# RWKV-7 in a three-mixer block: token shift in the in-projection's epilogue, one preparation block, and recurrence, head norm, bonus and gate in one block that starts the out-projection's weights

## The diff under test

1. The token shift moves into the input projection. For tiles 0 to 8, ScalarE now evicts each bank twice, once as it is into `z_rw` (L1645) and once scaled by one minus mu (L1646); POOL adds the neighbours from `z_rw`; VectorE makes one operation (`mix`), scaling the sum and adding the scaled part. The first five groups' banks are freed by ScalarE. The tanh of the decay and gate inputs is made there too (`squash`). VectorE still copies the other tiles.
2. The three up-projection weights are loaded in retention, on its SP queue.
3. The rest of the preparation is one block. The square root and the reciprocal become a logarithm and an exponential with factor -0.5. The log decays are kept in a table of 65 columns per chunk, whose edge column is the negated half, and one exponential of that table gives the inclusive and the exclusive decays, read at two offsets. VectorE's order is written anew.
4. Recurrence, head norm, bonus and gate are one block. It issues the first four weight loads of `out1` on SP and rounds the first two slots on ScalarE; VectorE takes their low parts in eight pieces of 128x512, five between the steps and three behind the last. TensorE makes each step's outputs in that step, adds `rw_yl` by a matmul with the identity, and sums the bonus in step 3, from products that POOL makes (a scaling and a multiplication for each of two tiles).
5. `out1` is marked as begun.

```diff
+    def take_lo_part(self, eng, i, q):
...
+        part = eng.tensor_tensor(self.w_lo[:, i % self.SPLIT, q:q + 2, :], self.raw[:, i % self.RAW, q:q + 2, :],
+                                 self.w_hi[:, i % self.SPLIT, q:q + 2, :].bitcast(F32), ALU.subtract)
...
+            for t, n in zip(ups, ("rwkv_w_up", "rwkv_a_up")):
+                eng.dma_start(t[:, :], k.inp[n][bass.ds(l, 1), :, :, :].rearrange("a d r c -> (a d r) c"))\
+                   .then_inc(loaded, 16)
...
+    def take(self, eng, t, ps):
...
+        if t >= 2:
+            eng.wait_ge(self.mixed, t - 1)
+        eng.activation(self.z[:, t, 1:S + 1], ps, ACT.Copy).then_inc(self.evicted, 1)
+        eng.activation(self.part[:, t % 2, :], ps, ACT.Identity, scale=self.by[:, t:t + 1]).then_inc(self.scaled, 1)
...
+        eng.tensor_tensor(self.nb[:, t % 2, :], self.z[:, t, 0:S], self.z[:, t, 2:S + 2], ALU.add).then_inc(self.paired, 1)
...
+        eng.scalar_tensor_tensor(out=self.z[:, t, 1:S + 1], in0=self.nb[:, t % 2, :], scalar=self.by[:, 9 + t:10 + t],
+                                 in1=self.part[:, t % 2, :], op0=ALU.mult, op1=ALU.add).then_inc(self.mixed, 1)
...
+        eng.activation(self.z[:, 7, 1:S + 1], self.z[:, 7, 1:S + 1], ACT.Tanh).then_inc(self.squashed, 1)
...
+            eng.wait_ge(shift.scaled, s.index + 2)
+            eng.sem_inc(banks_free, 1)
...
+            if 0 < g <= last + 1:
+                for t in (2 * g - 2, 2 * g - 1):
+                    if t < 9:
+                        shift.mix(eng, t)
...
-                    for t in (7, 6, 8, 2, 3, 0, 1, 4, 5):
-                        eng.tensor_tensor(nb[:, t, :], z[:, t, 0:S], z[:, t, 2:S + 2], ALU.add).then_inc(summed2, 1)
...
-                        eng.scalar_tensor_tensor(out=nb[:, t, :], in0=nb[:, t, :], scalar=0.5, in1=mid[:, t, :],
-                                                 op0=ALU.mult, op1=ALU.subtract).then_inc(diffed, 1)
...
-                        eng.reciprocal(kn[:, t, :], kn[:, t, :]).then_inc(k_inv, 1)
...
-                        eng.tensor_tensor(Le[:, c % 2, :], L[:, c % 2, :], lw[:, c, :], ALU.subtract).then_inc(l_ex, 1)
...
+                    eng.activation(sq[:, t, :], tile(2 + t), ACT.Square, scale=kkc[:, t:t + 1]).then_inc(k_squared, 1)
...
+                    eng.activation(to, ps[i][:, :], ACT.Tanh, scale=0.5, bias=b).then_inc(w_tanh, 1)
+                eng.preload_act_table_set("natural_log_exp_and_others")
...
+                    eng.activation(kn[:, t, :], kn[:, t, :], ACT.Ln).then_inc(k_log, 1)
...
+                    eng.activation(kn[:, t, :], kn[:, t, :], ACT.Exp, scale=-0.5).then_inc(k_inv, 1)
...
+                    eng.activation(chunks(En[:, c % 2, :]), inclusive(L, c), ACT.Exp, scale=-1.0).then_inc(e_neg, 1)
+                    eng.activation(Ep[:, c % 2, :, :], L[:, c % 2, :, :], ACT.Exp).then_inc(e_pos, 1)
...
+                    eng.tensor_scalar(rho[:, c, :], chunks(Lc[:, c % 2, :])[:, :, last], 0.5, None, ALU.mult)\
+                       .then_inc(rho_done, 1)
+                    eng.tensor_scalar(edge(L, c), chunks(Lc[:, c % 2, :])[:, :, last], -0.5, None, ALU.mult)\
+                       .then_inc(l_ready, 1)
...
+                    eng.tensor_tensor(inclusive(L, c), chunks(Lc[:, c % 2, :]), ref, ALU.subtract).then_inc(l_ready, 1)
...
+                    eng.tensor_tensor(chunks(feat["A"][:, c, :]), chunks(kk[:, t, :]), exclusive(Ep, c), ALU.mult)\
+                       .then_inc(f_done, 1)
...
+                decays(0)
...
+                decays(1)
...
+                    eng.scalar_tensor_tensor(out=kk[:, t, :], in0=tile(2 + t), scalar=kkc[:, t:t + 1], in1=kn[:, t, :],
+                                             op0=ALU.mult, op1=ALU.mult).then_inc(k_done, 1)
+                affine(0)
+                affine(1)
+                eng.wait_ge(k_done, 2)
+                features(0)
+                decays(2)
+                affine(2)
+                affine(3)
+                features(1)
+                decays(3)
+                features(2)
+                features(3)
...
-        norm_features(nc, k, ph, f"rwn{l}", yl[:, :, :], [([0], HD), ([1], HD)], k.sum64, k.eps[:, 1:2],
-                      cols("rwkv_ln_g", 2), yl[:, :, :], bias=cols("rwkv_ln_b", 2))
...
+            for i in range(base, min(base + Ring.AHEAD + Ring.RAW, ring.run_end[base])):
+                ring.load(eng, i)
...
+                eng.tensor_scalar(rk[:, t, :], z[:, t, 1:S + 1], r_k[:, t:t + 1], None, ALU.mult).then_inc(rk_scaled, 1)
...
+            for i in range(base, base + Ring.AHEAD):
+                ring.round_hi(eng, i)
...
+                eng.activation(sq[:, t, :], py[t][:, :], ACT.Square).then_inc(squared, 1)
...
+                for _ in range((0, 0, 0, 1, 2, 2, 3)[i]):
+                    ring.take_lo_part(eng, *parts.pop(0))
...
-                eng.tensor_tensor(yl[:, t, :], py[t][:, :], yl[:, t, :], ALU.add).then_inc(y_done, 1)
...
+                eng.tensor_tensor(o[:, t, :], rk[:, t, :], extra[:, t, :], ALU.add)
...
+                eng.matmul(py[t][:, :], k.ident, yl[:, t, :], start=True, stop=False)
...
+                if i == 3:
+                    for t in (0, 1):
+                        eng.wait_ge(rk_done, t + 1)
+                        eng.matmul(pb[t][:, :], k.sum64, rk[:, t, :], start=True, stop=True).then_inc(rk_summed, 1)
...
-            k.ring.add_run(run, run[0] is f1[0])
+            k.ring.add_run(run, run[0] is f1[0] or run[0] in out1)
```

585 lines of the change are left out of this document (308 added, 277 removed).

## The program it belongs to

```python
def centred_shift(t, mu):
    prev = jnp.pad(t[:, :-1], ((0, 0), (1, 0), (0, 0)))
    nxt = jnp.pad(t[:, 1:], ((0, 0), (0, 1), (0, 0)))
    return t + mu * (0.5 * (prev + nxt) - t)

def rwkv7_mixer(z, mu, w0, w_up, a0, a_up, g_up, k_k, k_a, r_k, ln_g, ln_b):
    z = centred_shift(z, mu)
    r, k, v, g_lo, w_lo, a_lo = split_cols(z, [...])
    w_raw = w0 + jnp.einsum('bsdr,drc->bsdc', jnp.tanh(w_lo), w_up)
    decay = jnp.exp(-jnp.exp(-jax.nn.softplus(-w_raw) - 0.5))
    a = jax.nn.sigmoid(a0 + jnp.einsum('bsdr,drc->bsdc', a_lo, a_up))
    g = jax.nn.sigmoid(g_lo) @ g_up
    kk = k * k_k
    kk = kk / jnp.maximum(jnp.linalg.norm(kk, axis=-1, keepdims=True), 1e-12)
    k_mod = k * (1.0 + (a - 1.0) * k_a)
    def step(state, inp):
        w_t, kk_t, kka_t, k_t, v_t, r_t = inp
        sk = jnp.einsum('dbhvk,dbhk->dbhv', state, kk_t)
        new = (state * w_t[..., None, :] - sk[..., :, None] * kka_t[..., None, :]
               + v_t[..., :, None] * k_t[..., None, :])
        ...
    y = head_norm(y, RWKV_LN_EPS) * ln_g + ln_b
    bonus = jnp.sum(rh * kh * r_k, axis=-1, keepdims=True) * vh
    return (y + bonus) * g
```

## Where the time went without the edit

| | |
|---|---|
| median of 3 runs | 4063.92 us (4063.86 to 4067.2) |
| profiled execution, own time | 4060.8 us |
| its span in the trace | 4059.1 us |
| TensorE (PE) busy | 3622.0 us, 89% |
| VectorE (DVE) busy | 1894.8 us, 47% |
| ScalarE (ACT) busy | 1171.6 us, 29% |
| GpSimd (POOL) busy | 617.6 us, 15% |

### One profiled run, no edit

One profiled execution on the slowest core, in us unless ns is written; L12 is line 12 of the kernel. 1 busy time (PEld: TensorE's weight loads), 2 busy tenths in 40 slices (PEclk: granted clock), 3 DMA queues, 4 the chain that ended last, 5 costly groups with the idle time before them and its releaser, 6 DMA issues. The chain is left out here.

```text
span 4059.1 us, 51824 instructions
## 1 busy us (share of the span) xinstructions
PE 3622.0 (89%) x21972; PEld 2834.3 (70%) x21972; DVE 1894.8 (47%) x2580; ACT 1171.6 (29%) x1581; POOL 617.6 (15%) x416
## 2 busy tenths in 40 slices
PE   7999999387999999999838799998679999769999
PEld 6888763285888788876328588866558887547887
DVE  5766425744454566642674433343443334354332
ACT  3222215223222322222522322230443222153222
POOL 4211000320202121100042021200002210002112
PEclk9999999698999999999969899999689999779999
DMA  6565210002443456431000223221023332012321
GB/s 195 170 198 172 89 53 1 5 4 84 134 141 118 125 163 187 149 95 43 1 5 4 89 88 109 85 87 33 2 94 104 97 100 83 3 52 85 102 94 63
DMA packets 443674, 355.88 MB, mean 88 GB/s; under 512 B 15478, under 2 KB 440500, under 8 KB 443444
## 3 DMA queue, kind: packets, MB, share of 16 engines
q1 hardware_dynamic: 443444, 352.57, 27.6%
HBM read 350.43 MB, written 2.10 MB: 87 GB/s over the span
## 5 line engine op out<-in xcount | busy, mean ns | idle before, releaser
L560 DVE TENSOR_TENSOR ring_wlo<-ring_raw,ring_whi 128x2048 fp32r<-128x2048 f32 (+3 forms) x278 | 594.5, 2139 | 277.0 <-ACT ring_whi L551 244.6
L551 ACT ACTIVATE ring_whi<-ring_raw 128x2048 fp32r<-128x2048 f32 (+3 forms) x278 | 490.6, 1767 | 766.0 <-PE f_ps L845 254.0
L843 PE MATMUL f_ps<-act_hi,ring_whi 128*128 128x512 f32 x1280 | 502.7, 393 | 3.3 <-DVEq L974 3.3
L845 PE MATMUL f_ps<-act_hi,ring_wlo 128*128 128x512 f32 x1280 | 498.8, 390 | 0.0
L844 PE MATMUL f_ps<-act_lo,ring_whi 128*128 128x512 f32 x1280 | 498.4, 389 | 0.0
L933 POOL TENSOR_TENSOR f_glo<-f_v,f_ghi 128x512 fp32r<-128x512 f32 x88 | 237.8, 2702 | 1083.8 <-ACT f_ghi L925 1083.8
L843 PEld LDWEIGHTS f_ps<-act_hi,ring_whi 128*128 128x128 f32 x1280 | 240.4, 188 | 53.7 <-DVEq L974 5.0
L843 PE MATMUL f_ps<-f_ghi,ring_whi 128*128 128x512 f32 x704 | 277.5, 394 | 0.0
L845 PEld LDWEIGHTS f_ps<-act_hi,ring_wlo 128*128 128x128 f32 x1280 | 240.3, 188 | 51.1
L844 PEld LDWEIGHTS f_ps<-act_lo,ring_whi 128*128 128x128 f32 x1280 | 240.5, 188 | 49.1
L845 PE MATMUL f_ps<-f_ghi,ring_wlo 128*128 128x512 f32 x704 | 274.5, 390 | 0.0
(11 more groups left out here) (520 smaller groups left out, 6277.3 us busy)
## 6 DMA issues: line engine op xcount, KB each, us to landing
ring_raw<-in_w_ff_in SPq DMA_DIRECT2D x176, 512.0 KB, 4.8
f_ada_raw<-in_w_ada SPq DMA_DIRECT2D x128, 512.0 KB, 5.5
ring_raw<-in_w_mlp SPq DMA_DIRECT2D x64, 1024.0 KB, 5.1
ring_raw<-in_w_in SPq DMA_DIRECT2D x42, 1024.0 KB, 5.1
ring_raw<-in_w_ff_out SPq DMA_DIRECT2D x32, 768.0 KB, 4.6
ring_raw<-in_w_ff_out SPq DMA_DIRECT2D x32, 640.0 KB, 4.3
ring_raw<-in_w_out SPq DMA_DIRECT2D x16, 1024.0 KB, 5.1
ada_raw<-in_w_ada SPq DMA_DIRECT2D x16, 512.0 KB, 7.6
```

The costliest lines, as they stand in the source:

```text
L551: eng.activation(self.w_hi[:, i % self.SPLIT, 0:s.nk, 0:w], self.raw[:, i % self.RAW, 0:s.nk, 0:w], ACT.Copy)\
L560: eng.tensor_tensor(self.w_lo[:, i % self.SPLIT, 0:s.nk, 0:w], self.raw[:, i % self.RAW, 0:s.nk, 0:w], self.w_hi[:, i % self.SPLIT, 0:s.nk ...
L843: eng.matmul(out, wh, o_hi[:, a, :], start=(s.first and q == 0), stop=False)
L845: mm = eng.matmul(out, wl, o_hi[:, a, :], start=False, stop=(s.last and q == s.nk - 1))
```

## On the chip

Faster: a run takes 2.7% less time than it did.

The changed kernel takes **3956.24 us** (median of 4 runs, 3952.62 to 3960.49) against 4065.18 us (4 runs) for the kernel before: ratio 0.9732, 95% interval 0.9715 to 0.9749. The forecast was 3958. Its profiled execution took 3952.6 us, with a span of 3950.9 us; before it was 4060.8 and 4059.1.

The account below looks back on a forecast made before the run. TensorE is busy for most of the span, so time is gained only where it waits. Per layer 35.7 + 18.8 - 1.2 = 53.3 us, twice 106; from the median 4063.9 that gives 3958 us, range 3941 to 3979.

Parts of the forecast that it names:

- Term A: Preparation, 73.7 us now: shift, reciprocals, subtractions and a block boundary leave it; saves 35.7 us per layer, bounds 31 to 42.
- I take full speed: Preparation's start: the eight up-projections run at the full clock right behind retention, with the norm sums ready by 5 us.
- The text's other bound: Preparation's start: with the up-projections at half speed, the norm sums come at about 9 us.
- Term B: Last chunk to out-projection: 46.3 us falls to 27.5 with early weights and joined blocks; saves 18.8 per layer, bounds 15 and 20.5.
- The low parts' overshoot: Recurrence loop: low parts of about 0.62 us in VectorE's 1.29 us holes lengthen the loop by 0.2 us.
- Term C: In-projection: TensorE waits for ScalarE's four passes before slot 2; costs 1.2 us per layer, bounds 1 and 5.
- the slow rival: In-projection: the longer wait before slot 2 drops the clock to 1.2 GHz; 92 us lost per layer, 4143 us, chance 0.02.
- POOL takes more: All VectorE work beside POOL at 2.2 times, also in in-projection and recurrence; 41 us saved per layer, 3982 us, chance 0.08.
- the matmuls stay at the full level: Preparation and recurrence keep full clock, features do not feel POOL; 61.5 us saved per layer, 3941 us, chance 0.08.

Follow-up runs that it names:

- Experiment 4: Changed kernel with POOL idle in the preparation: ScalarE makes its four affine operations, VectorE its eight products; 3946.6 us.
- experiment 2: Changed kernel with the token shift put back behind retention in a block of its own; 3996.39 us.
- experiment 8: Changed kernel with POOL idle in preparation, banks freed after two passes, tanh table loaded earlier, four more affine operations on ScalarE, low parts moved; 3940.65 us.
- Experiment 3: Changed kernel with the out-projection's weights asked for, rounded and split only when it begins; 3964.23 us.
- experiment 6: Changed kernel with all eight low parts behind the last recurrence step, instead of five between the steps; 3959.65 us in one execution.
- experiment 7: Changed kernel with the outputs of all states behind the last recurrence step instead of in each step; 3966.92 us.
- experiment 5: Changed kernel with ScalarE reading the scaled part from the evicted tile in SBUF, so banks come free after two passes, not four; 3953.89 us.
- the block alone: Kernel before with only the new joined block behind the chunks and its early weights, preparation and input projection as before; 4031.52 us.
- experiment 1: Each half alone on the kernel before: new block behind the chunks, 4031.52 us; new input projection and preparation, 3999.21 us.

## Review

### Why the prediction was right

**Term A, 35.7 forecast, 34.1 and 34.9 measured.** The order of bounds was right: VectorE sets the end, the first features wait for POOL, and the last eight go at 0.6 us apart. Experiment 4 shows what POOL costs there, experiment 2 the shift's share. Counted from retention's end at 723.79, the predicted and measured ends are: first decay step 6.2 and 7.1; second 10.3 and 11.9; keys and two rates 12.4 and 13.9; first features 17.3 and 19.1; second features 28.1 and 28.4; last features 37.6 and 39.0. The preparation is 1.6 us late at the second decay step and 1.4 at the end, and two sentences lie behind that.

The first is "I take full speed" for the up-projections. It came from the mean clock of 0.58 over 723.3 to 745, read as 3.5 us of the full level from 723.3 on. The windows of the kernel before put the full level elsewhere in that stretch, behind the up-projections (two rows of the kernel before, then one of the changed kernel):

```profile
723.30:731.80 8.50, 2.87 (x8) 1.30 (x8) 6.83 (x8) 2.54 (x3) 7.86 (x8) 0.50 0.17 46
732.00:735.00 3.00, 0.37 (x2) 0.00 (x0) 2.96 (x3) 0.00 (x0) 3.00 (x3) 1.00 0.00 0
```

```profile
723.00:729.00 6.00, 4.89 (x12) 2.37 (x14) 1.86 (x8) 4.09 (x6) 0.00 (x0) 0.50 0.00 1
```

In the changed kernel, too, the level was low before retention's end, after TensorE had been idle since 720.9, and the up-projections ran low from their first one. The text's other bound, sums at about 9, is what came: 8.6. The second sentence is the table load, put right behind the squares, which stood behind the wait for the first matmul; in experiment 8 that load goes earlier, and the first decay step starts 0.8 us earlier.

The size of the contention came out partly by luck, because two errors cancel. The second features were put at three slow products of four; two were slow (1.09 and 1.74), and they end 1.5 us sooner after the affine steps than put. The third decay step took 4.7 us, as put (4.6), but the fourth took 5.8 and not 4.6, since its affine step and its scan were held up as well (1.31 and 1.58 us).

The table load took 1.28 us, and the next function started 0.01 us behind it. The Trainium skill, "ScalarE: Activation LUTs", section "What ACT_TABLE_LOAD costs", adds a drain and comes to about 2.66 us; the trace of the changed kernel shows no such gap either.

**Term B, 18.8 forecast, 20.0 and 18.4 measured.** The loop's end was put at 17.2 us behind the last chunk eviction, between a full and a half clock; it came at 16.1 and 17.5. Inside the loop the terms were less right than their sum. The identity matmuls, put at 0.8 us, kept the first state matmuls back by 0.6 and 2.2 us. POOL's four operations, put at 2, made the first two carry products 1.3 and 1.2 us longer (0.90 and 1.39 us in layer 0, 0.49 without POOL), a cost that no run took away. The low parts' overshoot, put at 0.2, is 0.7 by experiments 3 and 6. VectorE's work behind the loop was put at 8.6 and took 8.4 in both layers, and the way to the first matmul at 1.7 and took 1.8. ScalarE's norm was not last, but nearly: its last function ends at 893.17, and VectorE comes to that tile at 893.58. Experiment 3 shows the weights' share, experiment 6 that VectorE sets the end, experiment 7 what the interleaving is worth.

**Term C, 1.2 forecast, a wait of 1.02 and a stage longer by 1.3 and 1.0 measured,** and experiment 5 takes the wait away by freeing the banks earlier. TensorE waited in no later group of either layer, and the clock stayed at 1.00: the slow rival, that the stall would take the clock away, did not come. (Its "layer 2" is the second layer, here called layer 1.)

**The rivals.** "POOL takes more" was half of a true thing: POOL does take VectorE's time, 7.6 us per layer in the preparation, but the sum had some 6.4 of it (1.9 for each of two decay steps, 0.88 for each of three products), and the in-projection hides it. Of "the matmuls stay at the full level", the recurrence's part came: the state matmuls took 0.68 us per 16 in both layers, and only layer 1's identity matmuls ran low in front of them. The preparation's part did not come, and its features did feel POOL. The sum of the three terms by the trace is 34.5 + 19.2 - 1.1 = 52.6 us per layer, against 53.3. That the total came within 2 us is partly luck. Attention and retention moved by +2.1 and -3.7, though the change adds only the weight loads there and VectorE's and ScalarE's busy times in that stretch agree within 0.1 us. The loads are not the reason: experiment 2 has them and shows 146.5 and 148.9 us, the block alone has none and shows the same. What moves the stretch stays open.

### What to carry to other kernels

Work that sits on an engine in a stage where that engine is alone costs its full length; the same work under a stage bound by TensorE costs only the bank that it frees late (20 us against 1.1 here), so look for the stage where the data is first written. An engine that helps can cost more than it brings: count the helper's operations at the rows beside which they stand, since moving eight products from POOL to VectorE made VectorE itself finish earlier. Read a change by stretches between points that both traces have; the total carries several us from stages that the change does not touch.

### What the runs showed of the hardware that was not expected

- VectorE and POOL wait for each other's whole instructions. Ten VectorE operations of each layer's preparation took longer than alone, and each ends at a fixed distance behind the end of the POOL operation beside it: 8 columns 0.02 to 0.04 us, an affine step 0.28, a product or subtraction 0.54 to 0.55, a scan 1.07. That is the operation's own length (0.17, 0.42, 0.68, 1.22) less some 0.14, whatever the wait before it. With POOL idle the 8 columns take 0.17. The Trainium skill, "SBUF — State Buffer", section "SBUF: two separate sides", describes a pair of ports that GpSimd and VectorE's operations of certain forms hold for a whole instruction, while the other waits; the rows agree.
- The waiting seems to go the other way as well. POOL's four affine operations, all of one form, are 0.94 to 1.99 us long in layer 0, and its products 1.09 to 2.16. VectorE's operations that follow one another without a pause (738.17, 742.25, 748.83) keep their 0.68 or 0.69 while a POOL operation is open, and POOL's ends only after such a row of them. That POOL waits there is a reading of these rows; no run isolates it.
- The level of the clock at the start of a short block behind a dense stage was not the same twice: the identity matmuls took 1.96 us in layer 0 and 3.52 in layer 1 of one execution, behind the same code, and the block took 26.3 or 27.7 us in most runs: 26.3 in both layers of the block alone (experiment 1), and in experiment 4 it is layer 0 that took 27.7. What decides it stays open.
- Retention shows it too, where the change leaves the matmuls as they were: in layer 0 of the changed kernel four matmuls took 1.82 us, where the rows that follow show 1.08; in the kernel before the same four took 1.08.

```profile
702.02 1.82 PE L1297 MATMUL ret_po<-ret_prob,ret_v 128*64 128x512 f32 x4 [3.10 <-DVE ret_prob L1382]
...
705.74 1.08 PE L1297 MATMUL ret_po<-ret_prob,ret_v 128*64 128x512 f32 x4
```
